# Sums of a LayerNorm over eight feature tiles: added on GpSimd ahead of one product by ones, in place of eight products

### What does this kernel compute?

```python
for i in range(DEPTH):                       # DEPTH = 1
    z = h @ w_in[i]
    cv, cg, q, k, v, g, ga, gb = jnp.split(z, SPLIT_IDX, axis=-1)
    u = cv * jax.nn.sigmoid(cg)
    u = causal_depthwise_conv(u, conv_dw_w[i], conv_dw_b[i])            # 31 taps
    u = jax.nn.silu(layer_norm(u, conv_ln_g[i], conv_ln_b[i]))          # <- the sums of this LayerNorm
    y_conv = u @ w_conv_o[i] + b_conv_o[i]
    ...                                      # rotary, chunked retention, gates -> y_ret
    mix = jax.nn.sigmoid(ga + b_gate[i, 0]) * y_conv + jax.nn.sigmoid(gb + b_gate[i, 1]) * y_ret
    h = layer_norm(DEEPNORM_ALPHA * h + mix @ w_out[i], ln1_g[i], ln1_b[i])
    a = causal_depthwise_conv(h @ w_ffn_up[i], ffn_dw_w[i], ffn_dw_b[i])  # 3 taps
    a_gate, a_val = jnp.split(a, 2, axis=-1)
    f = (jax.nn.silu(a_gate) * a_val) @ w_ffn_down[i]
    e = (p[i] @ w_ple[i]) * jax.nn.sigmoid(h @ w_ple_gate[i] + b_ple_gate[i])
    h = layer_norm(DEEPNORM_ALPHA * h + f + e, ln2_g[i], ln2_b[i])
```

### Which lines change?

For blocks 1 to 7 GpSimd adds the eight f32 tiles of the convolution's output into one, and the eight tiles of squares into another, in 14 additions of 128 x 512, the last of each written in bf16. TensorE then does one product by ones for each sum, placed after the second token tile of the second half of the gate's products instead of between the halves. VectorE's eight casts to bf16 are gone in these blocks; ScalarE's read-out of the mean and VectorE's variance move two tiles later. Block 0 keeps the eight products.

```diff
+        YS, QS = FR[:, 0, :], FR[:, 1, :]
+        YSB, QSB = FRB[:, 2048:2560], FRB[:, 2560:3072]
...
             def conv_stats(b):
-                pe.wait_ge(yb_made, 8 * (b + 1))
+                if b > 0:
+                    pe.wait_ge(ys_made, b)
+                    pe.wait_ge(qs_made, b)
+                    for kind, X in (("m", YSB), ("e", QSB)):
+                        key = (kind, b)
+                        bk = take(key)
+                        pe.matmul(bk[:], lhsT=ONB[:], rhs=X, start=True, stop=True).then_inc(P.full_sem(key), 1)
+                    return
+                pe.wait_ge(yb_made, 8)
...
-                    if half == 0 and b + 1 < nblk:
-                        conv_stats(b + 1)
+                        if half == 1 and tt == 1 and b + 1 < nblk:
+                            conv_stats(b + 1)
...
-                    if i == 3 and b + 1 < nblk:
+                    if i == 5 and b + 1 < nblk:
                         conv_mean(b + 1)
...
-                if b + 1 < nblk:
-                    for f in range(8):
-                        conv_yb(b + 1, f)
-
...
-                    if i == 4 and b + 1 < nblk:
+                    if i == 6 and b + 1 < nblk:
                         conv_var(b + 1)
...
+            def conv_sums(b):
+                pool.wait_ge(c_y, 8 * b + 2)
+                step(tt2(YS, Y32[:, 0, :], Y32[:, 1, :], ALU.add))
+                pool.wait_ge(*P.freed(("dw", b, 0)))
+                pool.wait_ge(*P.freed(("dw", b, 1)))
+                step(tt2(QS, SQ[:, 0, :], SQ[:, 1, :], ALU.add))
+                for f in range(2, 8):
+                    pool.wait_ge(c_y, 8 * b + f + 1)
+                    pool.wait_ge(p_step, done[0] - 1)
+                    ins = tt2(YSB if f == 7 else YS, YS, Y32[:, f, :], ALU.add)
+                    if f == 7:
+                        ins.then_inc(ys_made, 1)
+                    else:
+                        step(ins)
+                    pool.wait_ge(*P.freed(("dw", b, f)))
+                    pool.wait_ge(p_step, done[0] - (f < 7))
+                    ins = tt2(QSB if f == 7 else QS, QS, SQ[:, f, :], ALU.add)
+                    if f == 7:
+                        ins.then_inc(qs_made, 1)
+                    else:
+                        step(ins)
...
                     tt2(HID[:, j, :], A2[:, j % 4, 0, :], A2[:, j % 4, 1, :], ALU.mult).then_inc(f_hid, 1)
+                if nxt:
+                    conv_sums(b + 1)
                 pool.wait_ge(*P.freed(("pg", b, 1, 3)))
```

More of the change, by code:

```diff
@@ L354, in build_nc @@
         ur_here = [sem("ur_here%d" % i) for i in range(2)]
+        ys_made, qs_made = sem("conv_y_sum"), sem("conv_square_sum")
         c_y, yb_made = sem("conv_y"), sem("conv_yb")
```

### Where does the old version spend its time?

One profiled execution on the slowest core, in us unless ns is written; L12 is line 12 of the kernel. 1 busy time (PEld: TensorE's weight loads), 2 busy tenths in 40 slices (PEclk: granted clock), 3 DMA queues, 4 the chain that ended last, 5 costly groups with the idle time before them and its releaser, 6 DMA issues.

```text
span 3253.4 us, 52730 instructions; the slowest of 8 cores (3235.2 to 3253.4 us)
## 1 busy us (share of the span) xinstructions
PE 3013.9 (93%) x16161; PEld 1410.2 (43%) x16448; DVE 1915.8 (59%) x3161; ACT 1452.2 (45%) x2233; POOL 1123.4 (35%) x1220
## 2 busy tenths in 40 slices
PE   4787776899999999999999999999999999999887
PEld 2343332344444444444444444444444444444443
DVE  3442354664677548754676647755576646774485
ACT  4575355554353525445263524534253543534151
POOL 4133211064323523165232634154330643233141
PEclk9899888999999999999999999999999999999999
DMA  9899797955655558455674568545574556554543
GB/s 283 250 320 316 256 304 248 318 187 194 185 162 175 183 188 230 150 196 167 200 204 152 180 200 201 169 164 167 201 221 155 182 195 186 166 175 138 174 134 123
DMA packets 197408, 650.48 MB, mean 200 GB/s; under 512 B 21648, under 2 KB 58512, under 8 KB 184976
## 3 DMA queue, kind: packets, MB, share of 16 engines
q1 hardware_dynamic: 172320, 570.50, 55.6%
q0 software_dynamic: 24816, 76.59, 7.2%
HBM read 528.29 MB, written 85.46 MB: 189 GB/s over the span
## 4 chain that ended last, share of the span: by engine, by line
PE 75%; DMA 10%; ACT 4%; DVE 4%; issue 3%; POOL 2%; SPq 2%; DVEq 0%; ACTq 0%; POOLq 0%
PE PS L456 37%; PE PS L543 11%; PE PS L754 7%; PE PS L667 6%; DMA weights_bf<-WR 4%; PE PS L682 3%; DMA WR<-weights 3%; PE PS L717 3%; DMA WR<-weights_bf 1%; PE PS L595 1%; ACT WR L786 1%; DMA RET<-weights 1%; PE PS L576 1%; SPq L1704 1%; PE PS L591 1%
## 5 line engine op out<-in xcount | busy, mean ns | idle before, releaser
L456 PE MATMUL PS<-BA,WR 128*128 128x512 bf16 x3260 | 740.3, 384 | 37.6 <-DVE WR L1145 29.3
L456 PE MATMUL PS<-BB,WR 128*128 128x512 bf16 x3020 | 693.2, 383 | 27.7 <-DMA WR<-weights_bf 20.4
L1095 DVE SCALAR_TENSOR_TENSOR FR<-PS,PAR,FR 128x511 f32<-128x511 f32 x704 | 508.2, 746 | 71.7 <-ACT ZHT L1050 35.7
L456 PEld LDWEIGHTS PS<-BA,WR 128*128 128x128 bf16 x3328 | 328.0, 99 | 438.3 <-issue 56.2
L456 PEld LDWEIGHTS PS<-BB,WR 128*128 128x128 bf16 x3072 | 300.1, 99 | 382.7 <-issue 39.9
L543 PE MATMUL PS<-WR,BB 128*128 128x512 bf16 x1992 | 449.4, 381 | 12.9 <-ACT WR L786 7.0
L1505 POOL TENSOR_TENSOR RET<-FR 128x512 bf16<-128x512 f32 x176 | 224.0, 1272 | 497.8 <-ACT FR L1037 497.8
L1047 ACT ACTIVATE FR<-PS,PAR 128x512 f32<-128x512 f32 x352 | 272.8, 778 | 238.7 <-PE PS L456 214.7
L1505 POOL TENSOR_TENSOR RET<-XFS 128x512 bf16<-128x512 f32 x128 | 160.1, 1270 | 496.5 <-DVE XFS L1092 494.7
L543 PEld LDWEIGHTS PS<-WR,BB 128*128 128x128 bf16 x2048 | 199.4, 98 | 249.9 <-issue 17.7
L754 PE MATMUL PS<-WR,RET 128*128 128x512 bf16 x1290 | 286.5, 379 | 11.3 <-ACT WR L786 5.0
(11 more groups left out here) (147 smaller groups left out, 3755.8 us busy)
## 6 DMA issues: line engine op xcount, KB each, us to landing
WR<-weights_bf SPq DMA_DIRECT2D x651, 512.0 KB, 4.5
weights_bf<-WR SPq DMA_DIRECT2D x95, 512.0 KB, 15.5
WR<-weights SPq DMA_DIRECT2D x26, 1024.0 KB, 15.0
Y<-weights SPq DMA_DIRECT2D x22, 1024.0 KB, 15.6
RET<-weights SPq DMA_DIRECT2D x20, 1024.0 KB, 15.4
RET<-UM SPq DMA_DIRECT2D x128, 135.0 KB, 6.1
XFS<-UM SPq DMA_DIRECT2D x128, 135.0 KB, 5.7
h_kept<-T POOLq DMA_DIRECT2D x32, 512.0 KB, 5.8
```

What stands on the lines that cost most here:

```text
L456: ins = pe.matmul(out, lhsT=W[:, kt, cols], rhs=X[:, kt, :], start=kt == 0, stop=kt == 7)
L1095: return dve.scalar_tensor_tensor(out=out, in0=in0, scalar=scalar, in1=in1, op0=op0, op1=op1)
```

### How fast was the old version?

| | before |
|---|---|
| median of 3 runs (lowest to highest) | 3260.62 us (3252.77 to 3770.3) |
| the profiled execution | 3254.97 us, span 3253.4 us |
| spans of the 8 cores | 3235.2 to 3253.4 us |
| mean granted TensorE clock of the cores | 0.975 to 0.978 |
| busy, share of the span: PE / DVE / ACT / POOL | 93% / 59% / 45% / 35% |
| chain that ended last: PE / DMA / ACT / DVE / POOL | 75% / 10% / 4% / 4% / 2% |

### What was predicted before the run?

TensorE was taken as the limit: 3.03 us saved per block, less some 0.5 us of new waiting, leaves 2.5 us, 17.7 us in all. Taken from the median and two lower earlier times, this gave 3240 us, range 3227 to 3257.

### Did it help?

About level: a run takes 0.41% less time than it did.

| | before | after |
|---|---|---|
| median of 23 runs each | 3260.34 us | 3247.0 us |
| ratio after to before | | 0.9959, 95% interval 0.9949 to 0.9968 |
| spans of the 8 cores, profiled execution | 3235.2 to 3253.4 us | 3221.1 to 3235.5 us |
| mean of those eight spans | 3244.4 us | 3228.0 us |

The ratio says 13.4 us less (3260.3 x 0.0041), between 10.4 and 16.6 us: a small gain, clear of noise.

The account below looks back on a forecast made before the run.

Parts of the forecast that it names:

- The products: TensorE before the gate's second half: two products replace sixteen at 0.216 us each, saving 3.03 us per block, 21.2 us over seven.
- The sums in time: GpSimd's fourteen additions take 17.9 us, so sums stand at about 1344.2, about 2 us before TensorE needs them at 1346.2.
- the feared doubling: GpSimd's bf16-to-f32 additions take twice 1.28 us: TensorE waits 7 us, 4 us a block slower, near 3285 us; no separate chance.
- The bank of the variance: Down products take the two sums' banks, which the variance frees: a new TensorE wait, some 0.5 us lost per block.
- The step that was mis-sized: VectorE in the gate stage: third tile's bias 2.06 us after its start, variance 2.07 us later, ending at 1351.4.

### Why was the prediction right, and which term was mis-sized?

The forecast was 17.7 us less; the ratio gave 13.4 us, between 10.4 and 16.6, and the median of 3247.0 us lies in the range given. The way and the cause were right; the time gained was about a quarter less than forecast. The main cause is the 14 products that TensorE no longer does in each of seven blocks: with the sixteen products put back at the new place, and all else as changed, the kernel took 1.0003 times the time before.

- **The products.** The step was that TensorE is the limit and that 14 matmuls of 0.216 us leave its line in each of seven blocks. The trace after shows 0.44 us where 3.46 us stood, and the gate's products close up behind. The interval of that 1.0003 is 0.9992 to 1.0015, so the new place, the eight casts saved on VectorE, the additions and the later read-out together bring nothing.
- **The sums in time.** GpSimd was forecast to need 17.9 us and to leave 2 us. It needed 17.4 us and left 2.5 us in the usual block; the addition that reads a bf16 tile takes 1.17 us, less than the f32 one's 1.28, so the feared doubling, which would have given 3285 us, is not there. In a block with a held update (below) the second product did wait, for 0.2 us, but for a bank and not for a sum.
- **The bank of the variance.** The down products, which follow the gate's, take the PSUM banks of the two sums, and VectorE's variance must have read these first. Forecast: 0.5 us lost per block. With twelve of the fourteen additions left out the wait is 0.6 us in each block; with all of them it is 0.59 to 0.72 us where no update is held. The mechanism was read rightly from the rows before. Part of this wait replaces one for weights that the down products had before: 3.9 us per core then, 1.3 us after.
- **The step that was mis-sized.** The forecast took VectorE's pace through the gate stage, 2.06 us a tile, from the trace before and kept it beside GpSimd's additions. That does not hold. VectorE's update of the residual tile T, both inputs in SBUF, waits for the running addition: the first two of a block take about 1.0 and 1.4 us instead of 0.69. In 5 of 48 blocks (second to seventh gate stage, 8 cores) the first one was held through four additions and took 4.5 us. Then the down products wait 2.94 us instead of about 0.65, and behind four of these five waits TensorE's granted clock fell from 1.00 (2.4 GHz) to 0.50 (1.2 GHz): 8 matmuls then took 3.2 us, where 15 had taken 3.0. Three cores with a held update took 372.7 us from one gate stage to the next, four without 368.3 us. With the twelve additions left out, no update took more than 0.69 us and no such wait was left.

Adding up over the five intervals from the second to the seventh gate stage, as means of the 8 cores in the profiled executions: the products are 15.15 us less (5 x 3.03). TensorE's idle time grew by 1.79 us, from 9.35 to 11.14: 4.54 us of new waiting for the variance, 2.17 us less for down weights that come late, 0.58 us less of other waits. The stretches at half clock, 1.71 us, cost 0.85 us more by an estimate at half pace. That leaves 12.5 us, and 12.5 us were measured (1872.2 to 1859.8), or 2.5 us a block, as forecast. This agreement is in part luck. The forecast did not have the delayed updates of T: about 2.4 us in the five blocks (4.54 us of waiting against the 2.95 us without the twelve additions, and the 0.85 us). Nor did it have the 2.17 us of saved waits for weights, and the two cancel.

Seven blocks of 2.5 us make 17.4 us, and the mean span of the cores fell by 16.4 us (3244.4 to 3228.0). The timed runs go by the slowest core and show 13.4 us, with 16.4 us just inside the interval; whether a difference is left there, and what makes it, stays open. Held updates do not explain which core was slowest in the profiled execution: one core with two of them had a span of 3225.2 us, one without any 3235.2 us, and the slowest, with one, 3235.5 us. The cores part mainly ahead of the second gate stage, which began between 937 and 952 us; in the five intervals they lie 5.7 us apart.

Reading mean and variance one tile earlier, with twelve of the fourteen additions left out as well, gave 0.9942 (0.9927 to 0.9957), 18.9 us less. So more of the 21.2 us can probably be had once both waits are gone, but that interval overlaps the change's own.

### What carries over to other kernels?

Where an engine is busy without gaps, work taken off it pays most of its length (here 2.5 of 3.03 us a block), but only up to the next engine in line: what that one did with time to spare is then on the path. A new wait can cost more than it lasts: behind waits of 2.94 us the granted clock was halved here. So when work moves to GpSimd, look for VectorE operations with both inputs in SBUF that will run beside it, and at what waits for them in order. And when a product moves in a ring of banks, follow which later product takes its bank and who frees it: that wait could be read from the trace before.

### What did the runs show of the hardware that was not expected?

- VectorE's operations with two SBUF inputs were held by GpSimd's additions (0.69 us became 0.95 to 1.07, 1.43, or 4.4 to 4.5 us), those with one input in PSUM were not (0.67 to 0.69 us throughout). The Trainium skill, page "SBUF — State Buffer", section "SBUF: two separate sides", says that VectorE and GpSimd share a pair of ports as an exclusive lock, taken for a whole instruction, and names a VectorE operation with two SBUF inputs as one that takes it, against a GpSimd operation that reads SBUF. The trace agrees: the update ends 0.55 us after the addition it waited for, and the next addition is then 0.45 us longer.
- The one that waits does not always come next: in the three kernels with all additions (the change, the one with the products put back, and the one that reads mean and variance a tile earlier) the first update of T was delayed in each of 144 blocks looked at, 131 times until the end of the running addition and 13 times through the three additions behind it as well. All 144 started 0.40 to 0.54 us before the end of the running addition, the 13 (0.44 to 0.54) among the others; what decides between them stays open.
- GpSimd's additions ran without gaps, 2.35 us for a pair, though each pair depends on the one before it: the kernel makes each addition wait for the one before last, and these waits show no idle time.
- TensorE's granted clock fell to 0.50 behind four of the five waits of 2.94 us and two of the three of 2.29 us, and not behind the waits of 0.59 to 0.72 us.
